# A two-block transformer layer: the second mixer's SSD part woven into its projections, and the output projection split by K

## The diff under test

- `g_b` becomes `g_b1` (four chunks: xBC's 1024 to 2559 and the chunk with dt) and `g_b3` (six chunks, z last). The narrow `g_b2` multiplies between them; its turn is put two steps into `g_b3`.
- The SSD part is cut into pieces (`Woven` generators, each with due steps) that run on TensorE, ScalarE and VectorE beside steps 8 to 86 of `g_b1` (steps 0 to 31), `g_b3` (32 to 79) and `g_oa` (80 to 95): xBC and xs units in PSUM banks 5 to 7 at steps 12 to 35, convolution at 15 to 38, softplus at 37 to 42, head h at step 46 + h (+ 2 from head 8 on), y in banks 4 and 5, segment sums in banks 6 and 7, the gating by z at 76 and 81.
- Silu of z moves into z's eviction. RMSNorm's factor is no longer multiplied into `ys`: the turn of `ys` starts without it, and the eviction of the half projection multiplies by it.
- The output projection is split by K: `g_oa` (ys, four chunks of four steps) right behind `g_b3`, evicted into x by VectorE; `g_ob` (yatt) after the attention. The second FFN's turn takes four units beside the last chunk of `g_ob` and four beside the first chunk of the FFN, in place of six and two.
- The loads of w1 move from ScalarE's queue at step 7 to POOL's queue, as eight loads of 512 KB, one per three steps from step 46 on. Those of w2 stay on ScalarE's.
- `xbcT`, `xc`, `gT` and `decay` get other places in SBUF, since xt is still in use.

```diff
+class Woven:
+    def __init__(self, pieces):
+        self.pieces = pieces
+        self.due = next(pieces, None)
+    def upto(self, step):
+        while self.due is not None and self.due <= step:
+            self.due = next(self.pieces, None)
...
-                turned_beside(source, self.turn, {(3, v): v for v in range(6)})
-                turned_beside(self.g, self.turn, {(0, 1): 6, (0, 2): 7})
+                turned_beside(source, self.turn, {(3, v): v for v in range(4)}, 2)
+                turned_beside(self.g, self.turn, {(0, v): v + 4 for v in range(4)}, 2)
...
-    g_b = Gemm(at, wview("w_in_2"), KD, 10, lhs_x)
+    FIRST, LAST = (2, 3, 4, 5), (6, 7, 8, 9, 0, 1)
+    g_b1 = Gemm(at, wview("w_in_2"), KD, 4, lhs_x, cols=lambda u: (CW * FIRST[u], 0), peeled=2)
...
+    g_b3 = Gemm(at, wview("w_in_2"), KD, 6, lhs_x, cols=lambda u: (CW * LAST[u], 0), peeled=3)
+    g_b3.hook_at = 2
...
         for i, kv_ in enumerate("kv"):
-            act.dma_start(w1[i][:, :, :], A[f"cmp_w1_{kv_}_2"].rearrange("o (u p) n -> p (o u) n", p=P)
-                          ).then_inc(w1_loaded, 16)
             act.dma_start(w2[i][:, :, :], A[f"cmp_w2_{kv_}_2"].rearrange("o (u p) n -> p (o u) n", p=P)
-                          ).then_inc(w1_loaded, 16)
+                          ).then_inc(w2_loaded, 16)
...
+    def evac_b_last(c, u, j):
+        for t in range(T):
+            last = nc.scalar.activation(proj2[:, t, CW * LAST[u]:CW * (LAST[u] + 1)], ps_gemm[2 * (c % 2) + t][:, :],
+                                        ACT.Copy if u < 4 else ACT.Silu, scale=rms_a.inv(t))
...
+    UNIT_AT = (12, 13, 20, 21, 28, 29, 31, 32, 34, 35, 42, 43, 44)
+    seg_at = lambda h: 46 + h + 2 * (h // 8)
...
+    def seg_tensor(pe):
+        for h in range(HS):
+            yield seg_at(h)
...
+    def y_tensor(pe):
+        for h in range(HS):
+            yield seg_at(h) + 3
...
+    def decay_vector(dve):
         for h in range(HS):
+            yield seg_at(h) + 2
...
+    def decay_scalar(act):
+        yield 41
...
         for h in range(HS):
+            yield seg_at(h) + 1
             act.wait_ge(seg_filled, h + 1)
...
+    def ys_tensor(pe):
+            yield (77, 78, 81, 81)[v]
...
+    def ys_scalar(act):
+            yield (79, 79, 82, 83)[v]
...
+    def ys_vector(dve):
+            yield (79, 79, 82, 82)[v]
...
+    def norm_s_scalar(act):
+        for f in range(2):
+            yield 83
...
+    g_oa = Gemm(at, wview("w_out_2"), 8, 4, lhs_x, peeled=2)
+    g_oa.needs = turn_ys.ready
...
+            last = nc.vector.scalar_tensor_tensor(xq_, ps_gemm[2 * (c % 2) + t][:, :], inv_s[:, t:t + 1], xq_, ALU.mult,
+                                                  ALU.add)
...
+    def last_z_scalar(act):
+        yield 82
+        last_z["evac"]()
...
+    hooks(g_b1, 0)
+    hooks(g_b3, 32)
+    hooks(g_oa, 80)
...
-    g_out2 = Gemm(at, wview("w_out_2"), KD, 4, lhs_x, peeled=2)
+    g_ob = Gemm(at, wview("w_out_2"), 8, 4, lhs_x, peeled=2, k0=8)
...
+    def w1_loads(q):
+        q.wait_ge(turn_scaled, units.at + 12)
+        for i, kv_ in enumerate("kv"):
+            src = A[f"cmp_w1_{kv_}_2"].rearrange("o (u p) n -> p (o u) n", p=P)
+            for f in range(4):
+                q.wait_ge(w_used, g_b3.w + 14 + 12 * i + 3 * f)
+                q.dma_start(w1[i][:, 4 * f:4 * f + 4, :], src[:, 4 * f:4 * f + 4, :]).then_inc(w1_loaded, 16)
```

More of the change, by code:

```diff
@@ L256, in tensor, with turn @@
             mm.then_inc(narrow_done, 1)
+        def turn(self, pe):
             pe.wait_ge(narrow_copied, self.n + 1)
@@ L564, in end, with __init__, fill, take @@
             return self.at + len(self.units)
+    class Units:
+        def __init__(self, units):
+            self.units, self.at = units, turns["n"]
+            turns["n"] += len(units)
+        def fill(self, pe, v):
+            n = self.at + v
+            pe.wait_ge(turn_scaled, n - 2)
+            self.units[v][0](pe, ps_turn[n % 3]).then_inc(turn_filled, 1)
+        def take(self, dve, v):
+            n = self.at + v
+            dve.wait_ge(turn_filled, n + 1)
+            self.units[v][1](dve, ps_turn[n % 3]).then_inc(turn_scaled, 1)
     turn_x = Turn(lambda k, t: x[:, t, k * P:(k + 1) * P], KD, xt_hi, xt_lo,
@@ L852, in turn_x_scalar, with turned_beside @@
             turn_x.high(act, v)
-    def turned_beside(g, turn, places):
-        later = {(u, min(s + 3, g.S - 1)): [] for u, s in places}
+    def turned_beside(g, turn, places, delay=3):
+        later = {(u, min(s + delay, g.S - 1)): [] for u, s in places}
         for (u, s), v in places.items():
-            later[u, min(s + 3, g.S - 1)].append(v)
+            later[u, min(s + delay, g.S - 1)].append(v)
         def pe(eng, u, s):
@@ L1556, in program @@
     PADW = 3 + SEQ
[L1557 to L1560, removed]
+    xbcT = place("xbcT", P2 + 41472, [12, PADW])
+    xc = place("xc", GT2, [12, SEQ])
+    gT = place("gT", SCR, [2, BL])
+    decay = place("decay", SCR + 3072, [3, BL])
+    sjunk = place("sjunk", SCR + 7680, [CW])
     xs = place("xs", PROJ, [T, 1024])
@@ L1578, in program @@
+    ssd_a, ssd_a_at = sem("ssd_scalar"), steps("exp_alog", "exp", "log")
     seg_filled, decay_ready, m2_ready, y_filled = sem("seg_filled"), sem("decay_ready"), sem("m2_ready"), sem("y_filled")
-    y_step = sem("y_step")
-    ps_y, ps_seg = ps[0:4], ps[4:7]
-    HS = 16
[L1583 to L1621, removed]
@@ new lines, in program, with xbc_unit, fill, take @@
+    ps_y, ps_seg = ps[4:6], ps[6:8]
+    def xbc_unit(u):
+        def fill(pe, bank):
+            for k in range(2):
+                for t in range(T):
+                    mm = pe.transpose(bank[:, k * SEQ + t * P:k * SEQ + (t + 1) * P],
+                                      proj2[:, t, XBC + (2 * u + k) * P:XBC + (2 * u + k + 1) * P], ident)
+            return mm
+        def take(dve, bank):
+            return dve.tensor_copy(xbcT[:, 2 * u:2 * u + 2, 3:PADW], bank[:, :].rearrange("p (a b) -> p a b", a=2))
+        return fill, take
@@ new lines, in xs_unit, with fill, g_unit @@
+    def xs_unit(t, m):
+        def fill(pe, bank):
+            for k in range(4):
+                mm = pe.transpose(bank[:, k * P:(k + 1) * P], xc[:, 4 * m + k, t * P:(t + 1) * P], ident)
+            return mm
+        return fill, lambda dve, bank: dve.tensor_copy(xs[:, t, 512 * m:512 * (m + 1)], bank[:, :])
+    def g_unit(g):
+        def fill(pe, bank):
+            return keys_by_queries(pe, bank, lambda kt: xc[:, 8 + g, kt * P:(kt + 1) * P],
+                                   lambda a, z: xc[:, 10 + g, a:z])
+        return fill, lambda dve, bank: dve.tensor_copy(gT[:, g, :], bank[:, 0:BL])
@@ new lines, in program, with units_tensor @@
+    units = Units([xbc_unit(u) for u in range(6)] + [xs_unit(t, m) for m in range(2) for t in range(T)]
+                  + [g_unit(0), g_unit(1), (sums_fill, sums_take)])
+    UNIT_AT = (12, 13, 20, 21, 28, 29, 31, 32, 34, 35, 42, 43, 44)
+    HS = 16
+    seg_at = lambda h: 46 + h + 2 * (h // 8)
+    def units_tensor(pe):
+        for v in range(13):
+            yield UNIT_AT[v]
+            if v < 6:
+                pe.wait_ge(evac_done, g_b1.c + v // 2 + 1)
+            elif v < 10:
+                pe.wait_ge(xc_ready, 4 * ((v - 6) // 2) + 4)
+            elif v < 12:
+                pe.wait_ge(xc_ready, 12)
+            else:
+                pe.wait_ge(ssd_v, ssd_v_at["decay_rate"])
+            units.fill(pe, v)
@@ new lines, in y_tensor @@
+    def y_tensor(pe):
+        for h in range(HS):
+            yield seg_at(h) + 3
+            if h == 0:
+                pe.wait_ge(turn_scaled, units.at + 13)
+                pe.wait_ge(ssd_v, ssd_v_at["xdt1"])
+            if h == 8:
+                pe.wait_ge(ssd_v, ssd_v_at["y1"])
+            pe.wait_ge(m2_ready, h + 1)
+            o = lambda t: ps_y[t][:, (h % 8) * 64:(h % 8 + 1) * 64]
+            m = lambda k: decay[:, h % 3, k * P:(k + 1) * P]
+            v = lambda t: xdt[:, t, h * 64:(h + 1) * 64]
+            pe.matmul(o(0), m(0), v(0), start=True, stop=True)
+            pe.matmul(o(1), m(1), v(0), start=True, stop=False)
+            pe.matmul(o(1), m(2), v(1), start=False, stop=True).then_inc(y_filled, 1)
@@ new lines, in units_vector, with conv_vector @@
+    def units_vector(dve):
+        yield 10
+        dve.memset(xbcT[:, :, 0:3], 0.0).then_inc(ssd_v, 1)
+        for v in range(13):
+            yield UNIT_AT[v] + 1
+            units.take(dve, v)
+    def conv_vector(dve):
+        for q in range(3):
+            for n in range(16):
+                yield 15 + 8 * q + n // 2
+                j, c = n // 4, 4 * q + n % 4
+                w = colb[:, 12 + 12 * j + c:13 + 12 * j + c]
+                src = xbcT[:, c, j:j + SEQ]
+                if j == 0:
+                    dve.wait_ge(turn_scaled, units.at + c // 2 + 1)
+                    dve.wait_ge(ssd_v, ssd_v_at["pad"])
+                    dve.tensor_scalar(xc[:, c, :], src, w, None, ALU.mult).then_inc(conv, 1)
```

(76 more changed lines are left out.)

205 lines of the change are left out of this document (112 added, 93 removed).

## The computation

```
u = rmsnorm(h, attn_norm_w)
z, xbc, dt_raw, q, kc, vc, ks, vs, kw, vw, gate = split(u @ w_in)    # 1024, 1536, 16, 1024, 6 x 256, 48
xbc = silu(conv1d(xbc, width 4) + conv_b);  xs, bm, cm = split(xbc)  # 1024, 256, 256
dt = softplus(dt_raw + dt_bias);  a = -exp(a_log)
y = ssd(xs * dt, a * dt, bm, cm) + d_skip * xs      # 16 heads of 64, chunks of 128 tokens
y_ssd = rmsnorm(y * silu(z), norm_w)
y_att = nsa(q, kc, vc, ks, vs, kw, vw, gate)        # compressed, selected and window attention
h = h + concat(y_ssd, y_att) @ w_out                # 2048 x 2048
```

## Baseline

| | us |
|---|---|
| median of three runs | 2866.94 (2866.01 to 2876.9) |
| the profiled execution | 2878.25 |
| its span | 2876.5 |
| TensorE, VectorE, ScalarE busy | 2643.6, 1700.2, 1172.3 |
| mean granted clock of TensorE | 0.966 of full speed |

### Profiler output for the unedited kernel

The page is one execution under the profiler, slowest core; times in us unless marked ns, Lnnn a source line. Parts: engine busy times, 40 slices in busy tenths (PEclk is TensorE's granted clock), DMA queues, the critical chain, the costliest instruction groups (busy, mean ns, idle before and its releaser), DMA issues.

```text
span 2876.5 us, 33630 instructions
## 1 busy us (share of the span) xinstructions
PE 2643.6 (92%) x12265; PEld 2190.6 (76%) x12265; DVE 1700.2 (59%) x2218; ACT 1172.3 (41%) x1467; POOL 150.6 (5%) x212
## 2 busy tenths in 40 slices
PE   3999996959989999999999799668999999999998
PEld 2878885747768888888888688657788888888886
DVE  5887886776866764545445444556554554554444
ACT  2443335323344444444334444324454444444443
POOL 2211110101101100000000000000000000000000
PEclk9999997978999999999999999889999999999999
DMA  7978892835848866666555766100366666665554
GB/s 275 327 259 267 287 308 88 281 119 176 313 147 278 279 208 187 190 189 201 193 194 187 213 191 194 46 1 1 113 196 191 188 190 189 190 189 185 195 191 161
DMA packets 269637, 559.33 MB, mean 194 GB/s; under 512 B 22656, under 2 KB 28112, under 8 KB 268880
## 3 DMA queue, kind: packets, MB, share of 16 engines
q1 hardware_dynamic: 230576, 445.18, 49.3%
q0 software_dynamic: 27904, 100.68, 10.6%
q10 hardware_dynamic: 11040, 11.92, 1.3%
HBM read 555.60 MB, written 2.11 MB: 194 GB/s over the span
## 4 chain that ended last, share of the span: by engine, by line
PE 65%; DVE 3%; ACT 1%; ACTq 1%; issue 1%; DVEq 0%
PE ps L435 60%; PE ps L1308 1%; PE ps L1775 0%; PE ps L1926 0%; PE ps L470 0%; PE ps L1955 0%; ACTq L1541 0%; DVE nst L1971 0%; DVE xc L1644 0%; DVE pb L1986 0%; PE ps L1929 0%; PE ps L1937 0%; PE ps L1611 0%; PE ps L1957 0%; DVE w_lo L404 0%
## 5 line engine op out<-in xcount | busy, mean ns | idle before, releaser
L404 DVE TENSOR_TENSOR w_lo<-raw,w_hi 128x1024 fp32r<-128x1024 f32 x846 | 1034.9, 1224 | 938.2 <-PE ps L435 904.6
L375 ACT ACTIVATE w_hi<-raw 128x1024 fp32r<-128x1024 f32 x846 | 894.5, 1062 | 1215.2 <-PE ps L435 614.3
L435 PE MATMUL ps<-w_hi,xt_hi 128*128 128x512 f32 x2496 | 982.4, 394 | 35.6 <-DVE w_lo L404 35.5
L435 PE MATMUL ps<-w_hi,xt_lo 128*128 128x512 f32 x2496 | 974.3, 390 | 0.0
L435 PE MATMUL ps<-w_lo,xt_hi 128*128 128x512 f32 x2496 | 974.0, 390 | 0.0
L435 PEld LDWEIGHTS ps<-w_hi,xt_hi 128*128 128x128 f32 x2496 | 470.0, 188 | 139.4 <-issue 34.5
L435 PEld LDWEIGHTS ps<-w_hi,xt_lo 128*128 128x128 f32 x2496 | 469.9, 188 | 99.1
L435 PEld LDWEIGHTS ps<-w_lo,xt_hi 128*128 128x128 f32 x2496 | 470.3, 188 | 95.1
L435 PE MATMUL ps<-w_hi,ht_hi 128*128 128x512 f32 x704 | 274.7, 390 | 0.0
L435 PE MATMUL ps<-w_hi,ht_lo 128*128 128x512 f32 x704 | 274.0, 389 | 0.0
L435 PE MATMUL ps<-w_lo,ht_hi 128*128 128x512 f32 x704 | 273.9, 389 | 0.0
(11 more groups left out here) (345 smaller groups left out, 1634.7 us busy)
## 6 DMA issues: line engine op xcount, KB each, us to landing
raw<-in_w_in SPq DMA_DIRECT2D x208, 512.0 KB, 4.6
raw<-in_w_ffn_in SPq DMA_DIRECT2D x176, 512.0 KB, 4.3
ada_raw<-in_w_ada POOLq DMA_DIRECT2D x144, 512.0 KB, 5.3
raw<-in_w_ffn_out SPq DMA_DIRECT2D x88, 512.0 KB, 4.3
raw<-in_w_gate SPq DMA_DIRECT2D x88, 512.0 KB, 3.7
raw<-in_w_up SPq DMA_DIRECT2D x88, 512.0 KB, 4.2
raw<-in_w_down SPq DMA_DIRECT2D x88, 512.0 KB, 3.6
raw<-in_w_out SPq DMA_DIRECT2D x64, 512.0 KB, 4.4
```

The lines of the kernel that those rows point to most:

```text
L375: act.activation(w_hi[:, w % HI, :, :], raw[:, w % RAW, :, :], ACT.Copy).then_inc(hi_ready, 1)
L404: dve.tensor_tensor(w_lo[:, w % LO, :, :], raw[:, w % RAW, :, :], w_hi[:, w % HI, :, :].bitcast(F32), ALU.subtract).then_inc(raw_used, 1)
L435: mm = pe.matmul(bank[t][:, :], g.lhs(part, g.k0 + 2 * s + k, t), weights[:, k, :], start=(s == 0 and k == 0 and n3 == 0), stop=(s == g.S ...
```

## Forecast, written ahead of the run

TensorE, busy 92%, was taken as the bound, its idle or slow time around the second mixer winnable. Terms: -5.7 from step 8 to the attention's end, -43.5 and -1.8 behind it, together -51.0: execution 2827, median 2816, range 2804 to 2838.

## On the chip

New time over old: 0.9848, so faster.

Four runs of the changed kernel took 2832.33 us in the median (2831.33 to 2834.38); four of the kernel before, the three of the table above and one more, 2871.92 (2866.01 to 2882.87). The ratio is 0.9848, 95% interval [0.9829, 0.9866]: faster by some 1.5%, inside the range, 16.3 us above the predicted 2816. The profiled execution took 2834.38 around a span of 2832.6; that of before took 2878.25 around 2876.5. So execution against execution 43.9 us were won where 51.0 were forecast.

A forecast was written before the change was run, and what follows sets the result against it.

The forecast's parts named there:

- issue stall: Ahead of step 8: ScalarE's DMA issues leave TensorE idle 13.24 us, forecast to go; rival that it stays: 2826, chance 0.09.
- 2.5 of slack: Ahead of step 8: 2.5 us left for ScalarE's two w2 issues before TensorE stalls; 1.5 taken, so no stall.
- the lead: Weight splits running ahead of TensorE, ScalarE up to three steps, VectorE one; woven pieces break it, heads keep slack 1.0 us.
- the slow rival: Heads and units: lead lost altogether, 16 x 3.5 = 56 us plus 25 us of stalls, 2892; chance 0.03.
- about 238: Forecast sign of being right: the span from step 8 to the end of step 79 near 238 us, clock 1.00.
- the turn of ys: Steps 80 to 84 of the half projection: TensorE waits 0.45, 1.35, 0.45 and 0.65 us, 2.9 in all.
- steps 50, 57 and 58: Head steps: evictions of 1.3 at 50 and 58, VectorE's wait for head 7's y at 57; stalls 0.3 and 0.9 us.
- 138.06: From the rotation to the first turn behind the attention: nothing changed, 138.06 us as before.
- The step that failed: Second FFN's start: moving two units of the next norm's turns into its first chunk was to cost the same.
- 2838: Upper end of the range, set to take in the issue stall and nearly all of the moderate one.
- rivals that did not happen: Issue stall stays, 2826, chance 0.09; woven pieces stall some, about 0.8 us each of 29, 2839, chance 0.11.

The follow-up runs named there:

- e1: The kernel before with only the w1 loads moved to the POOL queue: 2860.79 us, 0.9925 of before.
- e4: The changed kernel with all SSD pieces but the narrow turn moved behind step 79: 2863.65 us in one execution.
- e3: The changed kernel with ScalarE's exponentials of each head due one step earlier, ahead of the next weight split: 2911.07 us in one execution.
- e2: The changed kernel with the second FFN's turned units 0 to 3 spread over chunks 2 and 3 of the second half projection: 2827.59 us, 0.983 of before.
- after_again: The changed kernel, unchanged, five more runs beside nine of before: 2832.23 us, 0.9841 of before.
- e0: The kernel before, unchanged, profiled once more: 2866.08 us.
- e5: e2 plus rotation of q and k woven beside steps 85 to 94 and the second half's first weights split ahead of its turn: 2818.55 us, 0.9794 of before.

## Afterwards

### Why the prediction was right, and where it was off

**Right, the mechanism.** The issue stall comes from the 2 MB loads ahead of w2 in ScalarE's queue and not from w2's own cost; e1 shows it alone. The two w2 issues took 2.39 us where 1.5 was taken, and only just fit the 2.5 of slack. The woven pieces hide ScalarE's and VectorE's part, and TensorE's stalls are few; e4 takes the weaving away and loses 33.7, e3 takes the lead from the heads alone and ends above before, as the slow rival said, though at 80 and not at the rival's 56 for the heads, which left out the clock. From step 8 to the end of step 79 it is 240.1 us where about 238 was foretold. That w1's eight pieces on POOL hurt nothing held: no wait in the heads.

**Off, on one execution's sum: 7.1 us** (2827.25 forecast, 2834.38 measured), in three places.
- *Ahead of step 8, 2.05.* Step 8 starts at 1606.65 instead of 1604.60. Nothing was changed there: `scol` starts 0.46 later, and the first weight step behind it is 1.55 longer (chain of waits, before and then after). Over the nine profiles that step takes 2.97 to 5.40 us, so this is luck of the execution.

```profile
841.03 2.99 PE ps L435 x12
```

```profile
841.49 4.54 PE ps L451 x12
```

- *Step 8 to the second half's first turn, 2.1.* 427.5 (1606.65 to 2034.13) against the forecast 425.4. The stalls were 2.0 instead of 4.7: TensorE's waits there are the 1.4 and 0.5 at the turn of ys, foreseen as 1.35 and 0.45, while the two of 0.45 and 0.65 behind them and those at steps 50, 57 and 58 did not come. Against that the steps between foreign matmuls took 2.75 to 2.95 where 2.72 was taken, in the rows shown 2.80, and the attention 0.6 more than 138.06.
- *Behind it, 3.0.* The step that failed: "the next norm's turns move two units from the projection into the FFN's first chunk and cost the same". It counted the units and not where the helper puts their high halves in a chunk of four steps. The gap is 3.22 us and the step behind it 4.58 where e2 has 2.76: 5.0. The second half's first step was cheaper than before, 3.01 instead of 4.38, which gives 1.4 of it back; another 0.6 was won elsewhere and is not traced. e2 won 4.6 by moving the turns alone, so the cause of the gap is shown. How quick the first steps were is luck: after_again has the same gap with the step behind it at 3.01, and its second half begins with a step of 4.28.

**Off, from one execution to the median: 9.2 us.** "The profiled execution took 2878.25 around a span of 2876.5, 11 above the median, so it would become 2827; the median, 2866.94, becomes **2816**." That supposes that the changed kernel's median lies as far below its profile. But the 11 us part the two kinds of executions (e0), and the changed kernel was only seen in the longer. Its median lies 2.05 below its profiled execution, not 11.3. This is the larger half of the 16.3. A median of three, of which two were of the rarer kind, was a poor base; the gap between 2866.94 and 2876.9 among the three runs shown was there to be read, and the sum should have been left at 2827. Against runs of before that are nearly all of the longer kind, those beside after_again, the change is worth 46.1 us in the median.

**The range** held the time, though only because 2838 was set for rivals that did not happen; the errors were of another kind than its bounds counted.

### What to carry to other kernels

Follow a moved helper to the end of its chunk: a delay of steps that is clipped to a shorter chunk puts several pieces on one step, and the next stage's weights wait behind them. Before a gain is carried from one execution to a median, see whether the runs shown form two groups, and sum against the group that the profile belongs to. Weave work in only behind the splits that the next step needs: one step too early cost 80 us here for 54 of waits (e3). Keep large loads out of the queue of an engine that TensorE waits for; that alone was a third of the gain (e1). And where TensorE waits for work that another engine had time for beside the matmuls just before, as VectorE had for the rotation (e5), that work is the next to move.

### What the runs showed that was not expected

- The clock of a stage that no edit touched differs from execution to execution of the same kernel, 0.62 against 1.00 between 640 and 660 us, and the marker behind it by 14.45 us. What decides it is open.
- How long a DMA issue held ScalarE went with what stood ahead of it in its queue: 0.39 us with nothing there, 1.90 and 2.14 for w2k behind the narrow load, 4.2 to 6.9 for the w2 issues behind a w1 of 2 MB, and only 0.49 for w2v where w2k alone stood before it (e1 and the changed kernel).
- Sixteen waits of some 3.4 us within a dense stream cost half as much again as their own length: 54 became 80 (e3). A single one of 3.22 us was followed by a step 1.8 longer in one profile of the changed kernel; in the other, after 3.21 us, the step behind it was 0.25 longer. What decides it is open.
